# Expert weights in 1 MB units with two rows per partition, in a ring of eight

**Profiler page.** The page is one execution under the profiler, slowest core; times in us unless marked ns, Lnnn a source line. Parts: engine busy times, 40 slices in busy tenths (PEclk is TensorE's granted clock), DMA queues, the critical chain, the costliest instruction groups (busy, mean ns, idle before and its releaser), DMA issues.

```text
span 2267.5 us, 20555 instructions
## 1 busy us (share of the span) xinstructions
PE 2100.2 (93%) x7934; PEld 1130.9 (50%) x7934; DVE 527.6 (23%) x1014; ACT 301.0 (13%) x694; POOL 76.7 (3%) x107
## 2 busy tenths in 40 slices
PE   7999998999999999998999999999999888888886
PEld 4444463344444444644678887887888411111111
DVE  1472393254451000104410001014222300000000
ACT  2200181200000000204410000114001200000000
POOL 0010000010012300000000000000000000000000
PEclk9999999999999999999999999999999999999999
DMA  9572201255557321312144543443362799999997
GB/s 352 204 246 85 74 1 56 62 189 167 167 186 187 106 70 56 102 47 75 55 123 155 177 139 102 154 143 93 119 228 99 277 387 409 410 410 409 410 410 312
DMA packets 115444, 422.51 MB, mean 186 GB/s; under 512 B 12912, under 2 KB 15088, under 8 KB 115184
## 3 DMA queue, kind: packets, MB, share of 16 engines
q1 hardware_dynamic: 102160, 372.50, 45.7%
q0 software_dynamic: 13216, 49.06, 7.1%
HBM read 420.47 MB, written 2.95 MB: 187 GB/s over the span
## 4 chain that ended last, share of the span: by engine, by line
PE 73%; DMA 19%; DVE 6%; issue 1%; ACT 1%; SPq 0%; DVEq 0%; ACTq 0%
PE ps L591 55%; DMA ring<-in_up 9%; PE ps L681 6%; DMA ring<-in_down 4%; DMA ring<-in_gate 4%; PE ps L987 2%; PE ps L747 2%; PE ps L771 2%; DVE small L1515 1%; PE ps L760 1%; DMA ring<-in_memkv 1%; PE ps L700 1%; PE ps L735 1%; DMA aux<-in_ada 1%; PE ps L879 1%
## 5 line engine op out<-in xcount | busy, mean ns | idle before, releaser
L591 PE MATMUL ps<-xn,ring 128*128 128x256 f32 (+1 forms) x3264 | 980.7, 463 | 7.3 <-ACT xn L1097 5.2
L591 PEld LDWEIGHTS ps<-xn,ring 128*128 128x128 f32 x3264 | 624.3, 192 | 361.6 <-issue 302.7
L591 PE MATMUL ps<-big,ring 128*128 128x256 f32 (+1 forms) x1088 | 315.0, 451 | 14.1 <-DVE big L1322 11.5
L591 PEld LDWEIGHTS ps<-big,ring 128*128 128x128 f32 x1088 | 207.6, 191 | 122.1 <-issue 97.8
L987 PE MATMUL ps<-ring,aux 128*32 128x512 f32 x932 | 214.3, 603 | 39.2 <-DMA ring<-in_up 24.4
L987 PEld LDWEIGHTS ps<-ring,aux 128*32 128x32 f32 x932 | 32.7, 108 | 214.5 <-DMA ring<-in_up 123.6
L987 PE MATMUL ps<-ring,work 128*32 128x512 f32 x420 | 101.7, 604 | 22.4 <-DMA ring<-in_down 17.5
L681 PE MATMUL ps<-ring,xn 128*128 128x512 f32 x256 | 111.3, 592 | 0.0
L1701 DVE TENSOR_TENSOR work<-work,ps 128x512 f32<-128x512 f32 x8 | 5.5, 688 | 438.2 <-PE ps L987 438.2
L1481 DVE TENSOR_TENSOR big<-work,ps 128x512 f32<-128x512 f32 (+2 forms) x44 | 24.4, 554 | 327.8 <-PE ps L591 327.8
L1060 ACT ACTIVATE work<-hT 128x256 f32<-128x256 f32 (+1 forms) x56 | 27.7, 506 | 452.4 <-DVE hT L1467 324.4
(11 more groups left out here) (212 smaller groups left out, 1116.1 us busy)
## 6 DMA issues: line engine op xcount, KB each, us to landing
ring<-in_up SPq DMA_DIRECT2D x120, 512.0 KB, 14.2
ring<-in_gate SPq DMA_DIRECT2D x113, 512.0 KB, 14.1
ring<-in_down SPq DMA_DIRECT2D x105, 512.0 KB, 14.2
ring<-in_gu SPq DMA_DIRECT2D x88, 512.0 KB, 3.6
aux<-in_ada POOLq DMA_DIRECT2D x54, 512.0 KB, 4.5
ring<-in_wqkv SPq DMA_DIRECT2D x48, 512.0 KB, 3.6
ring<-in_down SPq DMA_DIRECT2D x32, 704.0 KB, 4.1
ring<-in_win SPq DMA_DIRECT2D x44, 512.0 KB, 3.6
```

What stands on the lines that cost most here:

```text
L591: mm = pe.matmul(ps[:, bank(s, c), 0:T], ring[:, slot(s.u0, j), k * P:(k + 1) * P], rhs(kk), start=kk == 0, stop=kk == nk - 1)
```

**Starting point.**

- time, median of 3 runs: 2263.93 us (2261.92 to 2264.53)
- profiled execution, its own time: 2269.31 us
- its span: 2267.5 us
- TensorE busy: 2100.2 us, 93%
- weight loads of TensorE busy: 1130.9 us, 50%
- VectorE, ScalarE busy: 527.6 us, 301.0 us
- chain that ended last: PE 73%, DMA 19%, DVE 6%
- moved in all: 422.51 MB, mean 186 GB/s

**Task.**

```
aff = softmax((h @ w_router).astype(float32), axis=-1)
gates, idx = top_k(swapaxes(aff, 1, 2), cap)                 # cap = 32
xg = vmap(lambda hb, ib: hb[ib])(h, idx)
a = silu(einsum("becd,edf->becf", xg, w_gate)) * einsum("becd,edf->becf", xg, w_up)
yo = einsum("becf,efd->becd", a, w_down) * gates[..., None]
x = x + scatter_add(idx, yo)
return rmsnorm(x, norm_final_g)
```

**Change tried.** The expert weights come in units of 256 rows (1 MB): partition p of a unit holds the rows 2p and 2p+1, 8 KB that lie together in HBM. The ring has 8 units: six over the ring of the earlier stages (with a short tail that also takes the place of a part of the work tile), one in the context half of `hT` and one in the latent half, whose tile is now laid out as two separate halves. The first slot waits for the norm that is the last to read the context half, the next for the last unit of the stage before, and the eighth for the products that put the residual into the output sums (`s_seed`). To match the new order of rows, the gathered tokens (`hs`) and the hidden rows (`hp`) are written with even and odd features apart. TensorE waits for both experts' units, then does eight matmuls, and counts the units as used in the second half of them. Elsewhere only the addressing of `hT` changes.

```diff
-EXPERT_SLOTS = 12
+EXPERT_SLOTS = 8
-EARLY = 2 * KC
+EARLY = KC
+DOUBLE = 2 * UNIT
...
-        ring = sb("ring", [P, SLOTS, WIDE])
-        hT = sb("hT", [P, KC, TOK])
+        ring_all = sb("ring", [P, SLOTS * WIDE + UNIT])
+        ring = ring_all[:, 0:SLOTS * WIDE].rearrange("p (s n) -> p s n", s=SLOTS)
+        tail = ring_all[:, SLOTS * WIDE:SLOTS * WIDE + UNIT]
+        halves = sb("hT", [P, 2, KC, LAT])
+        hT = halves[:, :, :, :].rearrange("p a k t -> p k a t")
+        h2 = halves[:, 1]
...
-        work = sb("work", [P, 6144])
+        work = sb("work", [P, 5120])
...
-        early = [big[:, j * UNIT:(j + 1) * UNIT] for j in range(12)]
-        early += [aux[:, 7168 + j * UNIT:7168 + (j + 1) * UNIT] for j in range(EARLY - len(early))]
-        flat = ring[:, :, :].rearrange("p s n -> p (s n)")
-        expert_ring = [flat[:, j * UNIT:(j + 1) * UNIT] for j in range(SLOTS * WIDE // UNIT)]
-        expert_ring += [work[:, 5120:5120 + UNIT]]
+        early = [big[:, j * DOUBLE:(j + 1) * DOUBLE] for j in range(6)]
+        early += [aux[:, 7168 + j * DOUBLE:7168 + (j + 1) * DOUBLE] for j in range(EARLY - len(early))]
+        expert_ring = [ring_all[:, j * DOUBLE:(j + 1) * DOUBLE] for j in range(6)]
+        expert_ring = [halves[:, 0].rearrange("p k t -> p (k t)")] + expert_ring\
+            + [halves[:, 1].rearrange("p k t -> p (k t)")]
         assert len(expert_ring) == EXPERT_SLOTS
+        experts = {n: t[n].rearrange("(u a) p d -> u (a p d)", a=2).rearrange("u (p x) -> u p x", p=P)
+                   for n in ("gate", "up", "down")}
...
-            sp.wait_ge(s_used, u0)
-
             def pair_units(i, base, pair, parts):
 
                 for part, name in enumerate(parts):
-                    for j in range(16):
-                        n = 16 * part + j
+                    for j in range(8):
+                        n = 8 * part + j
                         slot = (base + n) % EXPERT_SLOTS
                         if base + n >= EXPERT_SLOTS:
-                            sp.wait_ge(s_used, i * 48 + (u0 + base + n - EXPERT_SLOTS + 1))
-                        sp.dma_start(expert_ring[slot],
-                                     t[name][i * 16 + (16 * pair + KC * (j % 2) + j // 2)])\
+                            sp.wait_ge(s_used, i * 24 + (u0 + base + n - EXPERT_SLOTS + 1))
+                        elif n == 0:
+                            sp.wait_ge(s_nD, NORM["n2"]["nd"])
+                        elif n == 1:
+                            sp.wait_ge(s_used, u0)
+                        elif n == EXPERT_SLOTS - 1:
+                            sp.wait_ge(s_seed, 1)
+                        sp.dma_start(expert_ring[slot], experts[name][i * 8 + (8 * pair + 4 * (j % 2) + j // 2)])\
                           .then_inc(s_eland[slot], 16)
...
             def product(i, base, part, lhs, ahead=False, between=None):
 
 
-                for j in range(16):
-                    k, e = j // 2, j % 2
-                    n = 16 * part + j
-                    if ahead:
-                        src = early[j]
-                    else:
-                        pe.wait_ge(s_eland[(base + n) % EXPERT_SLOTS],
-                                   i * (48 // EXPERT_SLOTS * 16) + 16 * ((base + n) // EXPERT_SLOTS + 1))
-                        src = expert_ring[(base + n) % EXPERT_SLOTS]
-                    for h in range(2):
-                        o = 64 * e + 32 * h
-                        mm = pe.matmul(ps[o:o + 32, (4, 5, 7)[part], :], lhs(k, e), src[:, h * 512:(h + 1) * 512],
-                                       start=k == 0, stop=k == KC - 1)
-                    if not ahead:
-                        mm.then_inc(s_used, 1)
-                    if between and e:
-                        between(k)
+                for kk in range(4):
+                    srcs = []
+                    for e in range(2):
+                        n = base + 8 * part + 2 * kk + e
+                        if ahead:
+                            srcs.append(early[2 * kk + e])
+                        else:
+                            pe.wait_ge(s_eland[n % EXPERT_SLOTS], i * (24 // EXPERT_SLOTS * 16)
+                                       + 16 * (n // EXPERT_SLOTS + 1))
+                            srcs.append(expert_ring[n % EXPERT_SLOTS])
+                    for a in range(2):
+                        k = 2 * kk + a
+                        for e in range(2):
+                            for h in range(2):
+                                o = 64 * e + 32 * h
+                                mm = pe.matmul(ps[o:o + 32, (4, 5, 7)[part], :], lhs(k, e),
+                                               srcs[e][:, a * UNIT + h * 512:a * UNIT + (h + 1) * 512], start=k == 0,
+                                               stop=k == KC - 1)
+                            if a and not ahead:
+                                mm.then_inc(s_used, 1)
+                        if between:
+                            between(k)
                 return mm
```

More of the change, by code:

```diff
@@ L194, in diffusion_moe_kernel @@
         diag = work[:, 4096:4608].rearrange("p (a b) -> p a b", b=P)
-        diag2 = work[:, 5120:5632].rearrange("p (a b) -> p a b", b=P)
+        diag2 = tail[:, 0:512].rearrange("p (a b) -> p a b", b=P)
         var, rs, tmp = small[:, 0:32], small[:, 32:64], small[:, 64:96]
@@ L200, in diffusion_moe_kernel @@
         stats = work[:, 4608:5120]
-        stats2 = work[:, 5120:6144].rearrange("p (b t) -> p b t", b=2)
-        silu_out = work[:, 5120:6144].rearrange("p (b t) -> p b t", b=2)
+        stats2 = tail.rearrange("p (b t) -> p b t", b=2)
+        silu_out = tail.rearrange("p (b t) -> p b t", b=2)
         ropet = work[:, 0:2048].rearrange("p (b c t) -> p b c t", b=4, c=2)
@@ L212, in diffusion_moe_kernel @@
         x2 = xn[:, :, 0:LAT]
-        h2 = hT[:, :, lat]
         memT = big[:, 0:KC * LAT].rearrange("p (k t) -> p k t", k=KC)
@@ L313, in diffusion_moe_kernel @@
         s_moe = sem("moe_pe")
+        s_seed = sem("tokens_in_output_sums")
         s_moeD = sem("moe_vector")
@@ L332, in diffusion_moe_kernel @@
             ("nmem", memT, memG, KC, LAT, "memkv", 0, None),
-            ("n0", hT[:, :, :], xn[:, :, :], KC, TOK, "mix0", 0, 0),
+            ("n0", hT, xn[:, :, :], KC, TOK, "mix0", 0, 0),
             ("sub", xn[:, :, :], xn[:, :, :], KC, TOK, "subln", 2, None),
-            ("n1", hT[:, :, :], xn[:, :, :], KC, TOK, "ffn0", 0, 1),
-            ("n2", hT[:, :, :], xn[:, :, :], KC, TOK, "mix1", 0, 2),
+            ("n1", hT, xn[:, :, :], KC, TOK, "ffn0", 0, 1),
+            ("n2", hT, xn[:, :, :], KC, TOK, "mix1", 0, 2),
             ("n3", h2, x2, KC, LAT, "ffn1", 0, 3),
@@ L446, in early_units @@
                 for j in range(a, b):
-                    sp.dma_start(early[j], t["down"][KC * (j % 2) + j // 2]).then_inc(s_early, 16)
+                    sp.dma_start(early[j], experts["down"][4 * (j % 2) + j // 2]).then_inc(s_early, 16)
             for s in st.values():
@@ L452, in _ @@
                     sp.wait_ge(s_used, st["mix"].u0 + 8)
-                    early_units(0, 12)
+                    early_units(0, 6)
                 if s.beside:
@@ L459, in _ @@
                         if s.name == "memk" and j == 3:
-                            sp.dma_start(hT[:, :, 0:CTX], t["ctxT"]).then_inc(s_x, 16)
-                            sp.dma_start(hT[:, :, lat], t["xT"]).then_inc(s_x, 16)
+                            sp.dma_start(halves[:, 0], t["ctxT"]).then_inc(s_x, 16)
+                            sp.dma_start(h2, t["xT"]).then_inc(s_x, 16)
                 elif s.units:
@@ L465, in _ @@
             sp.wait_ge(s_osb, JOBS["mem"][3])
-            early_units(12, EARLY)
+            early_units(6, EARLY)
             u0 = st["experts"].u0
-            sp.wait_ge(s_used, u0)
             def pair_units(i, base, pair, parts):
                 for part, name in enumerate(parts):
-                    for j in range(16):
-                        n = 16 * part + j
+                    for j in range(8):
+                        n = 8 * part + j
                         slot = (base + n) % EXPERT_SLOTS
                         if base + n >= EXPERT_SLOTS:
-                            sp.wait_ge(s_used, i * 48 + (u0 + base + n - EXPERT_SLOTS + 1))
-                        sp.dma_start(expert_ring[slot],
-                                     t[name][i * 16 + (16 * pair + KC * (j % 2) + j // 2)])\
+                            sp.wait_ge(s_used, i * 24 + (u0 + base + n - EXPERT_SLOTS + 1))
[6 more added lines that the diff above has]
+                        sp.dma_start(expert_ring[slot], experts[name][i * 8 + (8 * pair + 4 * (j % 2) + j // 2)])\
                           .then_inc(s_eland[slot], 16)
@@ L484, in _ @@
             with sp.Fori(0, NE // 2 - 1) as i:
-                pair_units(i, 32, 1, ("gate", "up", "down"))
+                pair_units(i, 16, 1, ("gate", "up", "down"))
             for q in range(2):
```

(46 more changed lines are left out.)

**After the run.** The edit saved 0.79% of the run time.

The changed kernel takes 2246.34 us (median of 4 runs, 2244.99 to 2247.49) against 2264.23 us for the kernel before in the same comparison (4 runs, 2261.92 to 2266.43): a ratio of 0.9921 with a 95% interval of 0.9904 to 0.9938, or 18 us less. The profiled execution after has a span of 2245.3 us. The profiled execution before has its own time, 2269.31 us, some 4 to 5 us above the median of its kernel, so the two spans differ by 22.2 us, and 4 us of that belong to the one execution.

The account below looks back on a forecast made before the run. Expert transfers set the pace from 1846 us on, TensorE waiting. From 2264 us, holes net of the later refill -4.5, rate -9.5 and tail +1.5 gave 2251; it predicted 2250 us, range 2240 to 2261.

Parts of the forecast that it names:

- The rate: Expert weight stream, 1794 to 2253 us: pieces of 8 KB instead of 4 load 2% faster, about -9.5 us; least certain term.
- The deeper ring: Start of the expert stage: ring of 8.4 MB instead of 6.3 loads 2.1 MB more in the first hole, worth 5.1 us.
- The later hole of the transfers: Expert stage, 1826 to 1838 us, where transfers lose a fifth: the deeper ring should close it, 2.4 us.
- The refill: Start of the expert stage: slots come back two at a time after eight matmuls, so first refill some 3 us later.
- The tail: Behind the last landing: eight matmuls, then the scatter, TensorE's clock may fall; +1 to +5 us, say +1.5.
- The strongest way to slower: Expert stage: 8 KB pieces no faster, 2 us hole at each of seven pairs, tail +5 us; about 2273 us; slower 0.05.

**Why the prediction was right.**

The time, 2246.3 us, lies in the range of 2240 to 2261 and some 4 us below the forecast 2250. The main cause is the rate of the expert weights: a row that lies in one piece of 8 KB instead of 4 KB streams at 422 GB/s instead of 410. Undoing that alone, with the 1 MB units and the ring of eight kept, brought the time back from 2246.3 to 2260.5 us and the rate back to 410: 12 to 14 of the 18 us.

The stage in numbers. Three columns are the change with one thing altered: a partition of a unit takes two rows that lie apart ("4 KB pieces", 2260.5 us); each row is loaded in two halves ("2 KB pieces", 2291.1 us); the ring has six units in place of eight ("ring of six", 2258.3 us). "First refill" is the first load that waits for a used slot, read from the SyncE queue; "last products" is the start of the last expert matmuls, which is the last landing. The bytes are all expert weights (201.3 MB) less the 8.4 MB of the first pair's down weights, loaded before the stage, and less the ring.

| us | before | the change | 4 KB pieces | 2 KB pieces | ring of six |
|---|---|---|---|---|---|
| issue of the first units behind the memory weights | 1757.05 | 1749.99 | 1749.88 | 1750.56 | 1752.64 |
| first refill | 1788.22 | 1782.54 | 1783.49 | 1783.08 | 1788.15 |
| last products | 2253.07 | 2227.05 | 2240.46 | 2270.94 | 2243.86 |
| span | 2267.5 | 2245.3 | 2258.8 | 2286.3 | 2259.2 |
| first refill to last products | 464.9 | 444.5 | 457.0 | 487.9 | 455.7 |
| MB behind the first refill | 186.6 | 184.5 | 184.5 | 184.5 | 186.6 |
| GB/s of the stage | 410 | 422 | 410 | 387 | 422 |
| MB over GB/s | 455.2 | 437.3 | 450.1 | 476.9 | 442.3 |
| rest: latency and holes | 9.7 | 7.2 | 6.9 | 11.0 | 13.4 |
| last products to the end | 14.4 | 18.3 | 18.3 | 15.4 | 15.3 |

- The rate was forecast at 2% more, 9.5 us, from a stretch of 0.75 us at the start of the kernel where an 8 KB load is in flight: 407 GB/s per unit of DMA share there against 398 in the stage. The mechanism held; the term was too small. It measured 2.9% (422 against 410) and 12.8 us (450.1 less 437.3, the same bytes). That the reading came near was luck: the same load in the same stretch gives 398 per unit in the trace of the change (426 GB/s at 1.07) and 414 with 4 KB pieces in the expert stage (426 at 1.03), so 407 did not tell 2% from nothing.
- Three sizes lie on one line. On each of the 16 engines a piece of 2, 4 and 8 KB takes 84.7, 159.8 and 310.6 ns (16 x bytes over GB/s). From 4 to 8 KB 150.8 ns are added, so a piece costs about 9 ns beside its bytes; the 2 KB rate was forecast by this at 388 GB/s and came out at 387. Without the 9 ns the line runs to 435 GB/s (16 x 4096 B in 150.8 ns). The Trainium skill, page "DMA: Bandwidth & Descriptors", section "Where 436 GB/s comes from", gives 435.2 GB/s as the ceiling of the SBUF ports; the line through these runs agrees, though no run came nearer than 422. The Trainium skill, page "DMA: Bandwidth & Descriptors", section "Why small descriptors are slow (HBM only)", names a fixed overhead of some three cycles per packet. These runs show a cost per piece at 2 to 8 KB too; whether the 9 ns are that overhead they do not show.
- The deeper ring was to load 2.1 MB more ahead of the products, for 5.1 us. The 5.1 us in the table are the same sum (2.1 MB at 410 GB/s) and no measurement of their own. The later hole of the transfers (1826 to 1838 us before, at a share of 0.80) was to close for 2.4 us; it closed, and the rest fell from 9.7 to 7.2. The forecast did not see how much hangs on the depth: with a ring of only six 1 MB units the kernel took 2258.3 us, 12 us more than the change and not 5. In the traces the bytes are 5.0 us of it and longer holes 6.2 (a rest of 13.4 against 7.2, with the transfers nearly at rest for 6 us behind the first pair). A first refill that came 3 us later behind the first units and a tail shorter by 3 us offset each other; both have to do with TensorE's clock (the 32 small products ahead of the first refill took 5.47 us at 0.69 with the ring of six, 3.84 at 1.00 in the change).
- The refill was to begin 3 us later, since two units come free at a time. From the first product to the first refill it went from 1.1 us (1787.1 to 1788.22) to 3.6 (1778.96 to 1782.54). The first product itself came 1.1 us earlier after the issue of the first units, so only 1.4 us of it show. That was TensorE's clock: the 32 small products just ahead took 3.84 us at a granted clock of 1.00, against 5.19 us at 0.73 in the kernel before. With 4 KB pieces, all else as in the change, they took 5.17 us at 0.73, so this gain is not tied to the larger units or the ring; what sets that level is open.
- The tail was forecast at +1 to +5 us, put into the sum as +1.5. It measured 3.8 us: 14.4 before, 18.3 after. Of that, 2.1 us lie up to the end of the last burst (3.1 us where the last products took 1.05) and 1.8 us in the scatter, 5.47 us against 3.70, for TensorE's clock had fallen: a granted clock of 0.50 in the second part of the burst, 0.67 in the scatter. With the ring of six, whose last burst (1.92 us) and scatter (3.70 us) ran at 1.00, the tail took 15.3 us; so the larger burst alone costs 0.9 us and the clock 3.0.
- One term was missing, the start: putting the residual in two halves makes each token load one piece of 8 KB per partition instead of eight of 1 KB. This alone took 2262.8 us against 2265.0, a ratio of 0.9986 (0.9975 to 0.9998), about 3 us.

In all the traces add up as 7.1 us at the start, 20.3 between the first refill and the last products (5.1 bytes, 12.8 rate, 2.4 holes), less 1.4 for the later refill and 3.8 for the tail: 22.2 us, the difference of the spans. With the 4 us that the profiled execution of before had beyond its median, 18 remain, which is what was measured. The forecast's terms add up to 2251.5 us (it wrote 2251 and then 2250). Against them the rate gave 3.3 us more, the start, which had no term, 3, and the refill 1.6, while the tail took 2.3 more. That these errors left only 4 us between forecast and result is luck.

The strongest way to slower that the prediction named, an unchanged rate with a hole at each pair, fails at both ends: 8 KB pieces do stream faster, and from 1846 us on the share stays at 1.01 in every window up to 2200.

**What to carry to other kernels.**

Where a stage moves at a steady rate with the DMA share at 1, look at the bytes that lie in one piece per partition: letting one partition take two neighbouring rows of a contraction needs a reordering of the other operand, and gave 2.9% of the rate here. (VectorE's reordered write of the hidden rows took 1.04 us in place of 0.69, once in each pair, while the transfers set the pace.) Larger units free their slots later, so give the ring its depth back at the same time; with six units instead of eight 12 of the 18 us were lost here. A profile of one execution stood 4 us off the median of its kernel, so take the size of a small term from runs that isolate it.

**What the runs showed of the hardware.**

- The cost of a piece: 84.7, 159.8 and 310.6 ns for 2, 4 and 8 KB on one DMA engine, so rates of 387, 410 and 422 GB/s. That 4 KB pieces lose 6% of the 435 GB/s to which the line runs was not expected.
- TensorE's clock: before, with four matmul instructions every 1.28 us and 0.2 us idle by the profile, the granted clock was 1.00 from 1788 us on, and so it was with the residual's two halves alone. With the same work in bursts of 16 instructions, one every 5 us, it was 0.81 on average from 1846 us on, and 0.69 to 0.87 in the three other kernels with such bursts: single bursts took 1.92 us at the full level (2.4 GHz), with about 3 us idle behind them, and up to 3.64 us at the half (1.2 GHz). As the transfers set the pace, this cost little but the tail, and not in every kernel: the scatter took 5.47 us in the change and 5.51 with 4 KB pieces, but 3.70 with 2 KB pieces and with the ring of six, whose last burst ran at the full level:

```profile
2238.93 3.22 PE L996 MATMUL ps<-ring,work 128*32 128x512 f32 x16 [3.04 <-DMA ring<-in_down]
2243.86 1.92 PE L996 MATMUL ps<-ring,work 128*32 128x512 f32 x16 [1.71 <-DMA ring<-in_down]
...
2246.52 3.70 PE L1039 MATMUL ps<-work 128*128 128x512 f32 x8 [0.73 <-ACT work L1308]
```

The two bursts here are the same work, 5 us apart, one slowed in part and one at the full level. What decides at which level the tail falls is open.
